# A hybrid decoder layer on eight cores: products of a core's own 64 tokens in plain float32 on column halves of the array

**Profiler page.** The page is one execution under the profiler, slowest core; times in us unless marked ns, Lnnn a source line. Parts: engine busy times, 40 slices in busy tenths (PEclk is TensorE's granted clock), DMA queues, the critical chain, the costliest instruction groups (busy, mean ns, idle before and its releaser), DMA issues.

```text
span 815.8 us, 9629 instructions; the slowest of 8 cores (805.6 to 815.8 us)
## 1 busy us (share of the span) xinstructions
PE 788.4 (97%) x3616; PEld 621.7 (76%) x3616; DVE 484.5 (59%) x632; ACT 399.1 (49%) x528; POOL 114.3 (14%) x134
## 2 busy tenths in 40 slices
PE   7999999999999999999999999999999998899996
PEld 6788888888888888888876777777788686677764
DVE  3743334333333333433658889997787668789973
ACT  4632222332322222322443655585977567589974
POOL 3122221222211100000510020040020031000000
PEclk9999999999999999999999999999999999999997
DMA  7332233222332232232173435643531979999991
GB/s 233 118 119 90 92 104 104 80 100 79 102 97 90 79 111 96 79 99 89 47 233 111 172 110 199 206 155 130 181 115 41 308 237 336 339 322 343 328 339 38
DMA packets 35806, 127.54 MB, mean 156 GB/s; under 512 B 4192, under 2 KB 4512, under 8 KB 35760
## 3 DMA queue, kind: packets, MB, share of 16 engines
q1 hardware_dynamic: 35424, 126.80, 47.2%
q0 software_dynamic: 192, 0.11, 0.2%
q10 hardware_dynamic: 144, 0.02, 0.0%
HBM read 126.64 MB, written 0.26 MB: 156 GB/s over the span
## 4 chain that ended last, share of the span: by engine, by line
PE 77%; DVE 9%; DMA 7%; ACT 3%; issue 2%; SPq 0%; POOL 0%; DVEq 0%; ACTq 0%
PE bank L1371 18%; PE bank L1372 18%; PE bank L1373 18%; DMA raw<-w 7%; PE bank L1402 5%; PE bank L1403 5%; DVE wL L968 4%; PE bank L1399 3%; PE bank L1493 2%; ACT wH L694 2%; PE bank L1535 1%; DVE yc L1003 1%; PE bank L1517 1%; PE bank L1512 1%; PE bank L1555 1%
## 5 line engine op out<-in xcount | busy, mean ns | idle before, releaser
L968 DVE TENSOR_TENSOR wL<-raw,wH 128x1024 fp32r<-128x1024 f32 (+1 forms) x219 | 269.0, 1249 | 205.9 <-ACT wH L694 204.8
L694 ACT ACTIVATE wH<-raw 128x1024 fp32r<-128x1024 f32 (+1 forms) x219 | 222.8, 1041 | 98.7 <-PE bank L1373 56.9
L1371 PE MATMUL bank<-aH,wH 128*128 128x512 f32 (+1 forms) x568 | 225.8, 397 | 5.2 <-DVE aL L1100 3.4
L1373 PE MATMUL bank<-aH,wL 128*128 128x512 f32 (+1 forms) x568 | 221.2, 389 | 0.0
L1372 PE MATMUL bank<-aL,wH 128*128 128x512 f32 (+1 forms) x568 | 221.2, 389 | 0.0
L1371 PEld LDWEIGHTS bank<-aH,wH 128*128 128x128 f32 x568 | 107.1, 189 | 34.6 <-DVE aL L1100 4.7
L1372 PEld LDWEIGHTS bank<-aL,wH 128*128 128x128 f32 x568 | 107.1, 189 | 25.3 <-issue 1.9
L1373 PEld LDWEIGHTS bank<-aH,wL 128*128 128x128 f32 x568 | 107.1, 188 | 24.5
L1372 PE MATMUL bank<-hL,wH 128*128 128x512 f32 x176 | 69.8, 396 | 0.0
L1371 PE MATMUL bank<-hH,wH 128*128 128x512 f32 x176 | 69.8, 396 | 0.0
L1373 PE MATMUL bank<-hH,wL 128*128 128x512 f32 x176 | 69.8, 396 | 0.0
(11 more groups left out here) (265 smaller groups left out, 914.2 us busy)
## 6 DMA issues: line engine op xcount, KB each, us to landing
raw<-w SPq DMA_DIRECT2D x221, 512.0 KB, 5.7
raw<-w SPq DMA_DIRECT2D x16, 448.0 KB, 3.1
xT<-xT_in SPq DMA_DIRECT2D x4, 512.0 KB, 11.1
raw<-w SPq DMA_DIRECT2D x2, 444.0 KB, 3.2
raw<-w SPq DMA_DIRECT2D x1, 296.0 KB, 2.9
outT<-xsk SPq DMA_DIRECT2D x2, 128.0 KB, 1.8
convc<-convc POOLq DMA_DIRECT2D x1, 60.0 KB, 7.2
gains<-gains ACTq DMA_DIRECT2D x1, 16.0 KB, 6.3
```

The source lines that it names most:

```text
L694: A(wH[SPLIT_OF[p]][:, 0:WIDTH[p]], raw[SLOT_OF[p]][:, 0:WIDTH[p]], ACT.Copy).then_inc(hi_done, 1)
L968: V.tensor_tensor(wL[SPLIT_OF[p]][:, 0:WIDTH[p]], raw[SLOT_OF[p]][:, 0:WIDTH[p]], wH[SPLIT_OF[p]][:, 0:WIDTH[p]].bitcast(F32), ALU.subtrac ...
L1371: mm(out, h, rh(b), start=first and b == 0, stop=False)
L1373: ins = mm(out, l, rh(b), start=False, stop=last and b == blocks - 1)
```

**Timings so far.**

| | before |
|---|---|
| median of the runs | 817.93 us |
| the profiled execution, time and span | 815.8 us on the slowest core (cores 805.6 to 815.8) |
| TensorE busy | 788.4 us (97%), 3616 matmul records |
| VectorE / ScalarE / GpSimd busy | 59% / 49% / 14% |
| HBM read | 126.64 MB, 156 GB/s over the span |
| chain that ended last | TensorE 77%, VectorE 9%, DMA 7%, ScalarE 3% |
| splits | 219 of ScalarE at 1041 ns, 219 of VectorE at 1249 ns (both means over all sizes) |

**Computes.**

```python
def swiglu(x, w_gate, w_up, w_down):
    return (jax.nn.silu(x @ w_gate) * (x @ w_up)) @ w_down

def hybrid_mixer(h, w_in, ...):
    proj = h @ w_in
    z, xbc, dt_raw, q, k, v, q_idx, k_idx, w_idx, g_ssm, g_att = jnp.split(proj, split_points, axis=-1)
    y_ssm = mamba2_branch(z, xbc, dt_raw, conv_w, conv_b, dt_bias, a_log, d_skip, ssm_norm)
    y_att = dsa_branch(q, k, v, q_idx, k_idx, w_idx)
    merged = jax.nn.sigmoid(g_ssm) * (y_ssm @ w_branch_ssm) + jax.nn.sigmoid(g_att) * (y_att @ w_branch_attn)
    return merged @ w_out

# one layer
x = x + 0.5 * swiglu(rms_norm(x, ffn1_norm), ...)
x = x + hybrid_mixer(rms_norm(x, mix_norm), ...)
x = x + 0.5 * swiglu(rms_norm(x, ffn2_norm), ...)
out = rms_norm(x, final_norm)
```

**Change tried.** Own panels are no longer split. For each block and each half of the output columns one plain float32 matmul is issued, with 64 stationary columns (the own tokens, unsplit) and 256 moving columns; the first half writes PSUM partitions 0 to 63, the second 64 to 127. A turn becomes two 128x128 transposes. The convolution input C of the own tokens is computed unsplit from 67 tokens. The split buffers are four throughout, and memory that becomes free is given to the ring of `raw` slots, which grows from 23 to 38 (four of its entries, two slots each, reuse split buffers once the last window panels are done with them).

```diff
-SPLIT_A, SPLIT_B = 4, 2
+SPLITS, AHEAD = 4, 5
+HALO = 3
+NEAR = OWN + HALO
 WARM = 28
 
-RAW_SLOTS = [(4, None, None), (1, ("logit", PAIRS - 1), "queries"), (5, ("pv", 1), "attention"), (1, ("own", "gs1", 3), "own"),
-             (1, ("att", KD // 2 - 1, 1), "values"), (8, ("x", XB - 1), "window"), (1, ("y", G - 1), "decays"),
-             (1, ("y", G - 1), "masks"), (1, ("ssm", XB // 2 - 1, 1), "ssm")]
+RAW_SLOTS = [(4, None, None), (6, ("down1", 3 * KD - 1), "mixer"), (1, ("logit", PAIRS - 1), "queries"),
+             (5, ("pv", 1), "attention"), (1, ("att", KD // 2 - 1, 1), "own"), (8, ("x", XB - 1), "window"),
+             (2, ("x", XB - 4), "pair"), (2, ("x", XB - 3), "pair"), (2, ("x", XB - 2), "pair"), (2, ("x", XB - 1), "pair"),
+             (1, ("y", G - 1), "decays"), (1, ("y", G - 1), "masks"), (1, ("gss", G - 1), "convs"),
+             (1, ("ssm", XB // 2 - 1, 1), "ssm"), (1, ("out", KD // 2 - 1, 1), "gates")]
...
-WHOLE = {PANEL[s] for s in steps_of("""
-down2.1.0 down2.3.0 down2.5.0 down2.7.0 out.1.0 out.1.1 own.ga0.1 own.ga1.2 own.ga1.3 own.gs1.2 own.q1.2
-own.qi.1 own.z0.2 own.z0.3 own.z1.0 own.z1.1 own.z1.3 ssm.0.0 ssm.2.1 up2.0.1 up2.1.2
-""")}
+WHOLE = {PANEL[_s] for _s in STEPS if _s[0] in OWN_STEPS or _s[0] == "C"}
...
 def split_ahead(done):
 
-    return min(N_PANELS, done + (SPL if done >= MIX_FREE else SPLIT_A) - 1)
-
+    n = done
+    while n < min(N_PANELS, done + AHEAD) and (SPLIT_BEFORE[n] is None or SPLIT_BEFORE[n] < done - 1):
+        n += 1
+    return n
...
-        yS = sb("yS", [XB, 2 * OWN], F32R)
+        yS = sb("yS", [XB, OWN])
...
-        aS = sb("aS", [KD, 2 * OWN], F32R)
+        aS, oS = sb("aS", [KD, NEAR]), sb("oS", [KD, OWN])
...
+        mS, aS2, squares = sb("mS", [KD, OWN]), sb("aS2", [KD, OWN]), sb("squares", [KD, 2, OWN])
...
-                A(tm[n % TM_RING][:], out_of(step)[:], ACT.Copy, scale=scale).then_inc(tm_done, 1)
+                A(tm[n % TM_RING][:], out_of(step)[:, 0:UNIT // 2], ACT.Copy, scale=scale).then_inc(tm_done, 1)
...
-            def high_hidden2(u):
-                act.wait_ge(hid2_done, u + 1)
-                A(hi_half(hS, 2 * u, 2), tiled(hid2[u % 2][:, 0:2 * OWN]), ACT.Copy).then_inc(h2hi_done, 1)
...
-                        A(qiT[:], tiled(out_of(step)[:], 2 * OWN), ACT.Copy, scale=float(HD ** -0.5)).then_inc(turn_out, 1)
+                        for half in range(2):
+                            ins = A(tiled(qiT[:].rearrange("p j q -> p (j q)"), 2 * OWN)[:, :, half * OWN:half * OWN + OWN], src,
+                                    ACT.Copy, scale=float(HD ** -0.5))
+                        ins.then_inc(turn_out, 1)
...
-                        V.tensor_copy(aS[:, :, 0:OWN], aH[:, :, O0:].bitcast(F32)).then_inc(aS_done, 1)
-                        dve.wait_ge(alo_done, 2 * KD)
-                        V.tensor_copy(aS[:, :, OWN:2 * OWN], aL[:, :, O0:].bitcast(F32)).then_inc(aS_done, 1)
+                        V.tensor_tensor(aS[:], xT[:, :, O0 - HALO:],
+                                        gains[:, 1].unsqueeze(2).to_broadcast([P, KD, NEAR]), ALU.mult).then_inc(aS_done, 1)
...
                     dve.wait_ge(x2_done, c + 1)
-                    V.tensor_tensor(xg[:, 4 * c:4 * c + 4], x2[:, 4 * c:4 * c + 4],
+                    V.tensor_tensor(aS2[:, 4 * c:4 * c + 4], x2[:, 4 * c:4 * c + 4],
                                     gains[:, 2, 4 * c:4 * c + 4].unsqueeze(2).to_broadcast([P, 4, OWN]), ALU.mult)\
                         .then_inc(xg_done, 1)
-                    dve.wait_ge(xg_done, c + 1)
-                    dve.wait_ge(a2hi_done, c + 1)
-                    V.tensor_tensor(lo_half(aS2, 4 * c), xg[:, 4 * c:4 * c + 4], hi_half(aS2, 4 * c).bitcast(F32),
-                                    ALU.subtract).then_inc(a2lo_done, 1)
...
-            def own(step, halves, k, k_last):
-
-                p, out = PANEL[step], out_of(step)[:]
-                if whole(p):
-                    pe.wait_ge(raw_ready[SLOT_OF[p]], (LAP[p] + 1) * 16)
-                else:
-                    wait_lo(pe, p)
+            def own(step, acts, k, k_last):
+
+                p, out = PANEL[step], out_of(step)
+                pe.wait_ge(raw_ready[SLOT_OF[p]], (LAP[p] + 1) * 16)
+                cols = raw[SLOT_OF[p]][:].rearrange("p (b j half q) -> p b j half q", b=2, j=2, half=2)
                 for b in range(2):
-                    cols = slice(b * UNIT, (b + 1) * UNIT)
-                    if whole(p):
-
-                        ins = mm(out, halves[:, 2 * k + b].bitcast(F32), raw[SLOT_OF[p]][:, cols],
+                    for half in range(2):
+                        ins = mm(out[half * OWN:half * OWN + OWN, 0:UNIT // 2], acts[:, 2 * k + b], cols[:, b, :, half],
                                  start=k == 0 and b == 0, stop=k == k_last and b == 1)
-                        continue
-                    mm(out, halves[:, 2 * k + b], wH[SPLIT_OF[p]][:, cols], start=k == 0 and b == 0, stop=False)
-                    ins = mm(out, halves[:, 2 * k + b], wL[SPLIT_OF[p]][:, cols], start=False, stop=k == k_last and b == 1)
                 ins.then_inc(panel_done, 1)
...
                 elif kind == "C":
-                    window(step, lambda b: aH[:, b, LAST:], lambda b: aL[:, b, LAST:], KD, n=P)
+                    p = PANEL[step]
+                    pe.wait_ge(aS_done, 1)
+                    pe.wait_ge(raw_ready[SLOT_OF[p]], (LAP[p] + 1) * 16)
+                    for b in range(KD):
+                        ins = mm(out[:, 0:NEAR], raw[SLOT_OF[p]][:, b * P:(b + 1) * P], aS[:, b], start=b == 0, stop=b == KD - 1)
+                    ins.then_inc(panel_done, 1)
                 elif kind == "own":
-                    pe.wait_ge(aS_done, 2)
-                    own(step, aS, step[2], KD // 2 - 1)
+                    pe.wait_ge(aS_done, 1)
+                    own(step, aS[:, :, HALO:], step[2], KD // 2 - 1)
...
-                    fold = flat(fold2[:]) if k == "qi" else fold2[:, 0]
-                    w_ = 2 * OWN if k == "qi" else OWN
-                    for j in range(4):
-                        ins = mm(out[:, j * w_:(j + 1) * w_], tm[n % TM_RING][:, j * P:(j + 1) * P], fold,
-                                 start=True, stop=True)
+                    for j in range(2):
+                        ins = nc.tensor.transpose(out[:, j * P:(j + 1) * P], tm[n % TM_RING][:, j * P:(j + 1) * P], ident[:])
                     ins.then_inc(aux_done, 1)
```

More of the change, by code:

```diff
@@ L202 @@
 MIX_FREE = PANEL[("down1", 3 * KD - 1)] + 1
-SPL = SPLIT_A + SPLIT_B
-SPLIT_OF, SPLIT_BEFORE, _slots, _last = [], [], deque(range(SPLIT_A)), {}
+SPLIT_OF, SPLIT_BEFORE, _slots, _last = [], [], deque(range(SPLITS)), {}
 for _n in range(N_PANELS):
-    if _n == MIX_FREE + SPLIT_A:
-        _slots.extendleft(range(SPL - 1, SPLIT_A - 1, -1))
     if whole(_n):
@@ L229 @@
         _more, _step, _place = RAW_SLOTS[_new]
-        _due = len(FREED) + (2 if _place == "window" else SPL - 1)
+        _due = len(FREED) + (2 if _place == "window" else SPLITS - 1 if _place == "mixer" else 0)
         if _step and _n < PANEL[_step] + panels_of(_step) + _due:
@@ L312, in build_layer @@
         raw = [sb(f"raw{i}", [SLOT]) for i in range(RAW_SLOTS[0][0])]
-        wH = [sb(f"wH{i}", [SLOT], F32R) for i in range(SPLIT_A)]
-        wL = [sb(f"wL{i}", [SLOT], F32R) for i in range(SPLIT_A)]
+        split_at = [[place[0] + (half * SPLITS + i) * 4 * SLOT for i in range(SPLITS)] for half in range(2)]
+        wH = [sb(f"wH{i}", [SLOT], F32R) for i in range(SPLITS)]
+        wL = [sb(f"wL{i}", [SLOT], F32R) for i in range(SPLITS)]
         sq_at = place[0]
@@ L346, in build_layer @@
         att_end = place[0]
-        wH += [sb(f"wH{SPLIT_A + i}", [SLOT], F32R) for i in range(SPLIT_B)]
-        wL += [sb(f"wL{SPLIT_A + i}", [SLOT], F32R) for i in range(SPLIT_B)]
+        mixer_at = place[0]
+        place[0] += 6 * 4 * SLOT
+        mixer_end = place[0]
         yS_at = place[0]
-        yS = sb("yS", [XB, 2 * OWN], F32R)
+        yS = sb("yS", [XB, OWN])
         yS_end = place[0]
@@ L359, in build_layer @@
         BT = sb("BT", [T])
+        convs_end = place[0]
         xw_at = place[0]
@@ L364, in build_layer @@
         prev = sb("prev", [GW])
-        tm = [sb(f"tm{i}", [UNIT]) for i in range(TM_RING)]
+        tm = [sb(f"tm{i}", [UNIT // 2]) for i in range(TM_RING)]
         qi_at = place[0]
@@ L371, in build_layer @@
         zs = sb("zs", [XB, OWN])
+        gT_at = place[0]
         gT = sb("gT", [2 * KD, OWN])
+        gT_end = place[0]
         dt_t, a_t, ncs_t = sb("dt_t", [CH, HEADS]), sb("a_t", [CH, HEADS]), sb("ncs_t", [CH, HEADS])
@@ L378, in build_layer @@
         Dn = [sb(f"Dn{i}", [P]) for i in range(2)]
-        cp, CT = sb("cp", [P]), [sb(f"CT{i}", [OWN]) for i in range(2)]
+        cp, CT = sb("cp", [NEAR]), [sb(f"CT{i}", [OWN]) for i in range(2)]
         M_at = place[0]
[L381 to L385, removed]
+        au, M = sb("au", [HG, OWN]), sb("M", [HG, OWN])
```

(108 more changed lines are left out.)

3 lines of the change are left out of this document (removed).

**Estimate beforehand.** TensorE was to bound the kernel from 410 us to the last window panel, x.15, and the DMA behind it. 818 - 22 (x.15) - 8 (ring) - 4 (end) gave about 783 us, range 764 to 822.

**Outcome.** The edit saved 3.1% of the run time.

The kernel after took 791.9 us (median of 4 runs, 790.09 to 792.09) against 819.08 us for the kernel before beside it: a ratio of 0.9686, 95% interval 0.9654 to 0.9718. One of the four executions of the kernel before (857.62 us) fell in a slower state, in which the cores of one die show a lower granted clock, as did one of a later run; the other three have 817.93 us in the middle, so that the gain is 26.0 us. The profiled execution spans 790.1 us on its slowest core, core 7 (781.6 to 790.1 over the cores).

What follows compares the result with a forecast made beforehand.

Steps and rivals of the forecast that it cites:

- The two column halves were to run side by side: Own panels on TensorE: eight passes of 256 columns, 0.215 us each, take 0.86 us side by side, 1.72 us otherwise; called likely.
- this other side: Halves run one after the other: 50 panels before x.15 cost 21 us net, DMA ends near 875 us; slower given 0.18.
- A panel at 0.86 us: TensorE time of an own panel in the new form, if its two column halves run side by side.
- A split panel alone: Old split panel on TensorE: four float32r records 0.23 us apart, so 0.93 us.
- the 39 split panels: Split panels up to x.15, the last window panel: the new form was to save 3 us on them.
- half of a step of four transposes: A turn was to fall from 0.84 us to half of a 0.45 us step, saving 0.62 us; 11 turns, 7 us.
- The convolution input C: Up to x.15, the last window panel: computing C in the new form was to save about 3 us.
- the change touches nothing until 410 us: Start of the kernel up to 410 us: no effect of the change.
- the last window panel (x.15) ends 22 us earlier: From 410 us to x.15, TensorE bounds; savings on whole panels, split panels, turns and C end x.15 22 us earlier.
- the DMA as the limit: Behind x.15: 92 panels no longer bind on TensorE; the DMA does, with about 70 panels or 107 us.
- The worth of the deeper ring, 8 us: At x.15 the deeper ring holds some five panels more, worth 8 us of the DMA time behind it.
- a shorter end, 4 us: Behind the DMA's end: without its splits the end follows 18 us later, entered in the sum as 4 us saved.

**Why the prediction was right in its range and not in all of its steps.**

The forecast was 783 us (764 to 822); 791.9 us was measured, 3.1% faster, a gain of 26 us where 35 us were forecast. The main cause of the gain is, by the runs, the TensorE work that the change takes off the turns and off the 21 panels that had run whole: with that work repeated and nothing else changed, the kernel took 809.5 us, so that 16 to 18 of the 26 us were gone. The repeated work is a little oversized: in the mixer it added 15.9 us, while eleven turns (0.84 us before, 0.37 us after) and eleven whole panels (1.72 us before, 1.01 us alone after) had saved about 13 us, an estimate from the chains. The second cause is the deeper ring of panel slots: without its last ten slots the kernel took 801.6 us. The third, smaller, is the freeing of VectorE and ScalarE: with dead work of the size of the 121 splits the kernel took 799.3 us. The three add up to 31 to 35 us, about the gain together with the 8 us that the change lost at the start of the mixer; their shares are rough, as dead and repeated work is not the real work.

- The two column halves were to run side by side, which I had taken as likely. This was right: seven panels took 6.22 us, and 12.24 us when both halves were sent to one column group; that kernel took 894.2 us, in place of my 875 us for this other side.
- A panel at 0.86 us was right for panels in a row (0.89 us) and too low for a panel alone (1.01 us), which is the usual case in the mixer. A split panel alone, forecast as 0.93 us, had taken 1.0 us too. So the 39 split panels there gained nothing, where I had put 3 us. A turn took 0.37 us, where I had put half of a step of four transposes, 0.22 us: two transposes between other products cost more than half of four. The convolution input C, put at 3 us, gave about that: four steps went from 2.7 to 1.8 us each.
- The step that failed was that the change touches nothing until 410 us and that the last window panel (x.15) ends 22 us earlier. I had read the stretch as a sum of TensorE work and had looked at no DMA wait at 400 us. In the mean over the eight cores of the profiled executions x.15 ended 9.8 us earlier (5.9 us on core 7, the slowest of the kernel after, and 18.7 us on core 0, the slowest of the kernel before). From the first turn of the mixer to x.15 the kernel became 16.0 us shorter, but it reached that turn 6.2 us later. The loss is the DMA queue: a panel that is not split holds its slot until TensorE has used it, and on core 7 the load behind waited 33.5 us for the slot. With the six new slots joining the ring three panels earlier the kernel took 784.2 us, 7.7 us less. That is near the 783 us of the forecast, but not by its terms: there too x.15 ended only 16 us earlier than in the kernel before.
- Behind the last window panel I had the DMA as the limit, with about 107 us. The limit was right: on core 7 it was full from 670 to about 775 us, at 297 to 346 GB/s. The time was about 10 us short: the last load landed 117.8 us behind that panel. The worth of the deeper ring, 8 us, was about right (9.7 us by the run without ten slots; from x.15 to the last load the kernel after takes 7.7 us less than the kernel before, in the mean over the cores).
- For the splits of VectorE and ScalarE I counted a shorter end, 4 us, and nothing more, as "TensorE hardly idled for them". That was a misreading: from 740 to 760 us VectorE of the kernel before was busy for 20.00 of 20 us on core 0, level with TensorE and the DMA, and its chain went through VectorE for 9% and ScalarE for 3% of the span. With three resources so near to full, the idle time of TensorE did not tell what the splits cost. The dead splits of true size cost 6 to 7 us; on core 7, 4.2 of 5.2 us lay behind the last load. The closing work behind the last load fell from 17.6 to 9.5 us on core 7, where I had 18 us: the kernel before still had to split the last panel (2.3 us) and then ran its last matmuls at 0.43 us in place of 0.23 us.

The errors cancelled only in part. The three terms of the forecast, 22, 8 and 4 us for x.15, the DMA behind it and the end, came out as 9.8, 7.7 and 7.7 us in the mean over the cores. The end gave back 4 of the 12 us that were missing in front of x.15, and that part of the nearness is luck.

**What to carry to other kernels.**

When a panel is no longer copied by a split, its slot is held until the matmul has run, so the order in which slots are reused must be looked at again: one slot wanted too early stopped the in-order load queue for 33.5 us and cost about 8 us on the slowest core, and three panels' difference in when new slots join the ring gave it back. Where several engines and the DMA are full in the same stretch, price each of them as if the others were gone; the change is worth what it takes off all of them, here down to the DMA. Price what stands between the last load and the end by itself; here it was 8 of the 26 us. And price a new kind of product both in a row and alone between other kinds.

**What the runs showed of the hardware.**

- Plain float32 matmuls of 64 stationary and 256 moving columns that alternate between PSUM partitions 0 to 63 and 64 to 127 took 0.11 us a record; in one column group they took 0.22 us a record (12.24 us for 56).
- The first such panel behind a full-width product cost about 0.14 us more than each further one: 1.01 us for one panel, 1.88 us for two, 6.22 us for seven.
- A short starving of TensorE cost more than its idle time: after the stall at 410 us (busy 1.80 of 5 us) the matmuls ran at a pitch of 0.43 us in place of 0.24 us for about 3.5 us, with a granted clock of 0.68 in the mean from 415 to 420 us. The kernel before shows the same at its end: busy 2.45 of 5 us from 790 to 795 us, then 0.43 us a matmul and a granted clock of 0.55 from 795 to 800 us.
